# Weight casts of a transformer layer: 36 in place of 32, those in the heads in 256 packets of 8,192 bytes

### What does this kernel compute?

```python
h = rmsnorm(x, norm_mix_g[l]) * (1.0 + sc_a) + sh_a
x = x + gt_a * hybrid_mixer(h, ...)          # MLA attention and mLSTM, 8 heads each
h = rmsnorm(x, norm_ffn_g[l]) * (1.0 + sc_m) + sh_m
x = x + gt_m * hier_moe(h, ...)              # 32 experts, each token goes to 2

def hier_moe(...):
    ...
    hg = jnp.einsum('td,edf->tef', t, w_gate_e[sl])
    hu = jnp.einsum('td,edf->tef', t, w_up_e[sl])
    act = jax.nn.silu(hg) * hu * comb[:, sl, None]
    out = out + jnp.einsum('tef,efd->td', act, w_down_e[sl])
```

### What does the change do?

The list of casts grows from 32 to 36; the number that each head issues goes from 4, 4, 3, 3, 3, 3, 3, 2 to 4, 4, 4, 4, 4, 3, 3, 3. Seven remain in the merging projections. The 29 casts in the heads are described with 256 pieces of 16,384 bytes read and 8,192 written, in place of 512 pieces of 8,192 read and 4,096 written. The pieces are taken in another order too: first the even ones of a pair, then the odd ones. The seven others keep their form. The four weights added are down of expert 21, up of expert 22, gate and down of expert 23.

```diff
-        EARLY = [i for i in range(3 * N_EXP) if i % 2][:32]
+        EARLY = [i for i in range(3 * N_EXP) if i % 2][:36]
+        SHORT = EARLY[:29]
         OWN_CASTS = 0
 
         def experts_bf16_pool(g, first, n):
             for i in EARLY[first:first + n]:
                 e, k = divmod(i, 3)
                 src = (w_ge, w_ue, w_de)[k][e * 512:(e + 1) * 512, :]
-                dst = wb_d[k][e * 128:(e + 1) * 128, :].rearrange("p (a n) -> (p a) n", a=4)
+                dst = wb_d[k][e * 128:(e + 1) * 128, :]
+                if i in SHORT:
+                    src = src.rearrange("(p b c) n -> b p (c n)", b=2, c=2)
+                    dst = dst.rearrange("p (b n) -> b p n", b=2)
+                else:
+                    dst = dst.rearrange("p (a n) -> (p a) n", a=4)
                 g.dma_start(out=dst, in_=src).then_inc(*J("conv", i))
...
-        CASTS = [4, 4, 3, 3, 3, 3, 3, 2]
+        CASTS = [4, 4, 4, 4, 4, 3, 3, 3]
```

### What does the profiler show before the change?

One profiled execution on the slowest core, in us unless ns is written; L12 is line 12 of the kernel. 1 busy time (PEld: TensorE's weight loads), 2 busy tenths in 40 slices (PEclk: granted clock), 3 DMA queues, 4 the chain that ended last, 5 costly groups with the idle time before them and its releaser, 6 DMA issues.

```text
span 2983.9 us, 42651 instructions; the slowest of 8 cores (2966.2 to 2983.9 us)
## 1 busy us (share of the span) xinstructions
PE 2356.5 (79%) x15224; PEld 1389.3 (47%) x15224; DVE 1115.4 (37%) x1988; ACT 1044.2 (35%) x1819; POOL 455.4 (15%) x530
## 2 busy tenths in 40 slices
PE   2389887866777778599899957867979999896865
PEld 1235443333333333244344436645657676665644
DVE  3536651554656656511111662211213232221211
ACT  4125421565566666511011313222323343332221
POOL 1000000000000000000000012312342433232311
PEclk8599998998888999799999978978999999897987
DMA  9989997899987776669994768999989999999996
GB/s 224 168 146 180 184 138 132 106 129 122 127 123 102 118 119 104 104 101 151 151 136 87 214 207 200 183 218 206 193 206 224 201 241 194 177 163 172 157 171 112
DMA packets 87164, 476.84 MB, mean 160 GB/s; under 512 B 40408, under 2 KB 40792, under 8 KB 58992
## 3 DMA queue, kind: packets, MB, share of 16 engines
q0 software_dynamic: 73920, 428.85, 82.3%
q1 hardware_dynamic: 13040, 45.26, 5.1%
HBM read 880.49 MB, written 161.60 MB: 349 GB/s over the span
## 4 chain that ended last, share of the span: by engine, by line
PE 38%; DMA 35%; ACT 11%; issue 7%; DVE 6%; another core or an unknown queue 1%; POOL 1%; DVEq 0%; ACTq 0%; POOLq 0%; SPq 0%
DMA D_out<-big 19%; PE ps L469 14%; PE ps L2249 7%; PE ps L1258 4%; DMA big<-D_w_ada 4%; PE ps L1856 4%; ACT big L2280 3%; DMA big<-D_w_up_e 3%; DMA big<-D_w_head 3%; DMA big<-D_w_pab 3%; DMA big<-D_xs,big 2%; DMA big<-D_x_ctx 1%; PE ps L1543 1%; PE ps L1546 1%
## 5 line engine op out<-in xcount | busy, mean ns | idle before, releaser
L2249 PE MATMUL ps<-big 128*128 128x256 bf16 x4992 | 604.8, 285 | 128.1 <-DVE big L2309 55.1
L469 PE MATMUL ps<-big 128*128 128x512 bf16 (+3 forms) x2880 | 634.1, 379 | 41.1 <-DMA big<-D_w_pab 16.7
L2249 PEld LDWEIGHTS ps<-big 128*128 128x128 bf16 x4992 | 507.4, 102 | 229.1 <-issue 145.7
L469 PEld LDWEIGHTS ps<-big 128*128 128x128 bf16 (+2 forms) x2880 | 272.8, 100 | 379.3 <-issue 86.4
L2280 ACT ACTIVATE big<-ps,big 128x256 bf16<-128x256 bf16 x624 | 288.8, 598 | 427.0 <-PE ps L2229 427.0
L2309 DVE SCALAR_TENSOR_TENSOR big<-ps,big 128x512 f32<-128x512 f32 x312 | 223.5, 747 | 316.3 <-DMA D_out<-big 218.3
L2263 PE MATMUL ps<-big 128*128 128x512 bf16 x1248 | 288.0, 386 | 10.7 <-ACT big L2280 7.6
L1258 PE MATMUL ps<-big 128*128 128x512 bf16 x1024 | 265.3, 395 | 26.4 <-DMA big<-D_w_head 25.6
L2302 DVE TENSOR_TENSOR big<-ps,big 128x512 bf16<-128x512 f32 x78 | 53.8, 691 | 574.6 <-PE ps L2249 510.6
L2183 POOL DMA_INDIRECT D_out<-big x78 | 125.1, 1604 | 612.5 <-DVE big L2309 354.0
L2263 PEld LDWEIGHTS ps<-big 128*128 128x128 bf16 x1248 | 120.6, 99 | 161.6 <-issue 34.9
(11 more groups left out here) (321 smaller groups left out, 2467.0 us busy)
## 6 DMA issues: line engine op xcount, KB each, us to landing
big<-D_w_down_e POOLq DMA_DIRECT2D x22, 2048.0 KB
big<-D_w_gate_e POOLq DMA_DIRECT2D x21, 2048.0 KB
big<-D_w_up_e POOLq DMA_DIRECT2D x21, 2048.0 KB
big<-D_w_ada POOLq DMA_DIRECT2D x14, 2048.0 KB, 27.8
D_bf_up<-D_w_up_e POOLq DMA_DIRECT2D x11, 2048.0 KB, 48.3
D_bf_gate<-D_w_gate_e POOLq DMA_DIRECT2D x11, 2048.0 KB, 58.5
big<-D_bf_up POOLq DMA_DIRECT2D x11, 2048.0 KB
big<-D_bf_gate POOLq DMA_DIRECT2D x11, 2048.0 KB
```

Of the source, the lines that this page charges most:

```text
L469: i = pe.matmul(bank(b)[0:m, 0:n], w[:, kc, m0:m0 + m], rhs[:, kc, t0:t0 + n], start=(kc == 0), stop=(kc == nk - 1))
L2249: i = pe.matmul(bank(b)[:, h * CAP:(h + 1) * CAP], w[:, kc, fc * 128:(fc + 1) * 128], xgT[s % 2][:, kc, :], start=(kc == 0), stop=(kc == K ...
```

### How long did it take before?

| what | before |
|---|---|
| median of 3 runs | 2997.61 us (2991.63 to 3004.39) |
| profiled execution, its time | 2985.45 us |
| profiled execution, span of its slowest core | 2983.9 us |
| spans of the 8 cores | 2966.2 to 2983.9 us |
| TensorE busy | 2356.5 us, 79% |
| software DMA queue, share of the 16 engines' span | 82.3%, 428.85 MB |
| casts, issue to landing, median: up, gate, down | 48.3, 58.5, 33.6 us |
| granted TensorE clock, cores 0 to 7 | 0.896 to 0.907 |

### Did it help?

Change in run time: +3.0%.

The changed kernel took 3098.51 us (median; 3083.13 us in the profiled execution) beside 3001.0 us for the kernel before: a ratio of 1.0303, 95% interval 1.0252 to 1.0353. It is about 91 us slower (0.0303 x 3001). In some runs of these kernels the cores of one die ran at a lower clock and took some per cent longer; the ratios leave such runs out, a kernel's median time beside a ratio doesn't, and for a kernel without a ratio the remaining runs are given one by one.

What follows compares the result with a forecast made beforehand. The prediction took DMA as nearly the limit in the heads and the limit late in the experts' stage. From 2997.6 us it took 25 us for the experts and added 5 us for the heads: 2978 us, range 2952 to 3006 us.

Steps and rivals of the forecast that it cites:

- Fewer, longer packets should make a cast somewhat cheaper: Heads: the first 29 casts get packets twice as long, taken to lower a cast's cost; 5 us credited, shown by no row.
- 5 us put back: Heads: credit for longer packets, 5 us of the 15.5 us that the second head loses.
- An average head has room: Heads: DMA busy 66 us of an 88.8 us head, so one more cast of 16.4 us fits, making 82 us.
- 5 to 15 us of stalls: Heads: estimated cost for the three new heads of four casts, as a head's last weights queue behind its casts.
- net cost of about 5 us: Heads: stalls less the credit for longer packets, about 5 us added to the kernel's time.
- 66 + 16.4 = 82 us: Average head: 0.74 x 88.8 = 66 us of DMA busy time plus 16.4 us for one more cast.
- My way to the other side: Heads 2, 3 and 4 lose 15.5 us each, 46 us, longer packets not helping; ends at 3019 us; chance of slower 0.18.
- The experts, -25 us: Experts 21 to 23: four weights read as 2 MB in place of 4 MB, saving 6.2 us each, 25 us in all.

### Why was the prediction wrong?

I forecast 2978 us; the kernel took 3098.51 us. The main cause is the form of the cast. Its access pattern is two long in its outermost dimension, and such a DMA was served by two of the core's 16 DMA engines: with one cast in flight 112 of the 128 packets of the weight load issued next after it started within 8 us and 16 waited, and with the same cast spread over sixteen engines none waited. Put back on all 16 with the same 256 packets, the ratio to the kernel before fell from 1.0303 to 1.0063; with one cast a head, a cast landed after about 89 us on two engines and 26 us on sixteen. A head's weight issued behind the casts is spread over all engines and has landed only when its share on the casts' engines has. In the first head of the changed kernel 64 of its 128 packets waited behind four casts, it landed 100.9 us after its issue (70.5 before), and TensorE stood for 38.2 us.

The Trainium skill has the rule, in "DMA: Bandwidth & Descriptors", section "Why a DMA increments its semaphore by 16 and not by 1": the number of engines is the largest up to 16 that divides the slowest dimension that isn't 1 on both sides, and for a DMA issued from GpSimd that gets fewer than 16 they are consecutive engines from a cursor that moves on. The trace agrees: two packets in flight with one cast, eight (188 of 400 samples) with four. Its "Rules for kernel authors" ask for a multiple of 16 outermost.

Point by point:

- "Fewer, longer packets should make a cast somewhat cheaper", with 5 us put back. This step failed twice. A cast went from 64 packets of 32,768 bytes to 256 of 8,192, so they became shorter. And the length doesn't matter here: on all engines, 36 casts gave 1.0044 with the one and 1.0063 with the other, and both take 18 to 19 us of the 16 engines. What mattered was in the diff, the dimension of 2 put in front, and wasn't priced at all. With 32 casts as before, the form alone costs 1.0267, about 80 us.
- "An average head has room", with 5 to 15 us of stalls for the three heads that get a fourth cast, which less the 5 us above made the forecast's net cost of about 5 us. This was too low. With the old form and 36 casts, these heads took 100.2, 102.7 and 104.4 us in place of 92.2, 90.2 and 88.6, 36 us more, and the counts cost 32 us in the heads and the merging by the ratio (50 by stage profiles of different sessions). The step that failed added a busy time to a busy time (66 + 16.4 = 82 us). The 66 us came from a share of 0.74 at 110 GB/s, which is 149 GB/s while busy, and full stretches moved only 123 to 128 GB/s. Taken by bytes it would have shown: a head with four casts writes 12.4 MB, at the 123 GB/s of a full stretch 101 us. My way to the other side (15.5 us a head, 46 us in all, no help from packets, 3019 us in the end) was near the truth for the counts, and still named neither the cause nor the size of the whole.
- The experts, -25 us for four weights read as 2 MB. This held: -26.7 us from the kernel before to the changed one, -19 us between the kernels with 32 and with 36 casts that were timed in one session.

In sum, forecast -25 + 5 = -20 us; measured about +80 us for the form alone and +13 us for the counts alone (-19 in the experts, which leaves +32 ahead of them), which is 93, against 91 for the whole.

### What carries over to other kernels?

Read the outermost dimension of a DMA's access pattern before its packet size: one of 2 turned a cast of 26 us into one of 89 us, and it delays every later transfer that is spread over all engines. A busy share of the DMA engines below 1 with TensorE waiting for DMA (0.69 here) is a sign of it, though with an outermost 4 and four casts in flight the share was 1.00 and the kernel slow all the same; the count of 4-byte packets in the page (14 x 128 a cast) is another. Whether one more transfer fits in a stage is reckoned in bytes at the rate of a full stretch, not by adding busy shares.

### What did the runs show that I had not expected?

- A busy share of 1.00 doesn't mean that the engines move all they can: they were at 1.00 with 109 and with 128 GB/s. A packet of 8,192 bytes of a cast took 0.625 us (median) with one cast on two engines and with four on eight, and 1.13 to 1.16 us (mean) with four casts a head on all 16; with one cast a head on 16 the mean was 0.81 to 1.14 us, by core. The first head's cast on eight times as many engines landed in 22.1 us in place of 88.5, four times as fast only. What sets the time of a packet wasn't tried.
- Four engines a cast help little over two when four casts are issued at once: the packets take 1.19 to 1.32 us in place of 0.72 to 0.75, and the kernel took 3081.1 and 3103.92 us. On cores 4 to 7 the heads were shorter than with two engines (721 to 728 us beside 726 to 748), on cores 0 to 3 not.
- GpSimd is held too. Issuing a cast with an outermost 2 took it 1.1 us, with 16 0.6 us. Once it stood 34.5 us ahead of the fourth cast of the second head, until 678.40; the first head's casts had ended at 663.5 and the weight behind them had just landed. What this wait costs by itself wasn't tried.
- The casts of the last head reach into the merging, which starts 16 to 17 us after the issue of that head's single cast: it took 414.8 us with that cast on two engines, 399.2 us with it on sixteen.
